# A diffusion trunk on one core: late modulation vectors moved from TensorE to VectorE, and relu with square of the lower blocks of quadrant pairs moved from ScalarE to one VectorE operation

## The edit

1. `BY_ROWS` holds 0 alone, so late vectors 11 to 21 are made by `late` on VectorE as well. TensorE loses for each of them 8 row products and a turn, VectorE loses the copy and gets three row sums with their accumulator reads, and SP waits for `proj_used` ahead of the loads into those slots. The end of `merge` has fewer small additions. `DVE_LINKS` counts waits of VectorE on itself.
2. Relu and square of the lower block of a pair leave ScalarE. VectorE does both in one operation, max(x, 0) * x on 128x640, right behind its last sum of the pair; it waits for its own sum and for ScalarE's square of the upper block.

```diff
--- before.py
+++ after.py
@@ -47,7 +47,7 @@
 BRANCHES = (1, 2, 0, 3)
 N_FLOW = 22
 PACK = 4
-BY_ROWS = (0, *range(11, N_FLOW))
+BY_ROWS = (0,)
 N_TURN = len(BY_ROWS) + N_EARLY // PACK
 B_GATE = N_WIN
 B_OUT = B_GATE + N_GATE + N_LATE
@@ -142,7 +142,7 @@
 TWO_PI_LO = 2 * math.pi - TWO_PI_HI
 ROUND = 12582912.0
 
-DVE_LINKS = 270
+DVE_LINKS = 303
 ACT_LINKS = 23
 
 
@@ -536,7 +536,7 @@
         op_low_in = signal("quadrant_operand_low_ready", 6 * (PAIRS - WHOLE))
         prod_done = signal("quadrant_product_ps", 7 * (PAIRS - WHOLE))
         quad_in = signal("quadrant_sums_taken", 5 * (PAIRS - WHOLE))
-        hid_relu = signal("hid_relu_and_first_products_kept", 2 * WHOLE + 4 * (PAIRS - WHOLE))
+        hid_relu = signal("hid_relu_and_first_products_kept", 2 * WHOLE + 3 * (PAIRS - WHOLE))
         hid_square = signal("hid_square", 32)
         hid_high = signal("hid_high", 32)
         hid_ready = signal("hid_ready", 32)
@@ -583,7 +583,7 @@
             return quad_in.nth(l, 5 * (p - WHOLE) + i)
 
         def relu_in(l, p, i):
-            return hid_relu.nth(l, 2 * WHOLE + 4 * (p - WHOLE) + i)
+            return hid_relu.nth(l, 2 * WHOLE + 3 * (p - WHOLE) + i)
 
         def whole_at(l, j):
             return block_done.nth(l, mlp_at(j) + 1)
@@ -2562,9 +2562,6 @@
 
             def lower_half(l, p, following=None):
 
-                act.wait_ge(*quadrant_in(l, p, 5))
-                a(hid_sq[:, 1], hid_sq[:, 1], ACT.Relu).then_inc(hid_relu.sem, 1)
-                hidden_square(l, 2 * p + 1, relu_in(l, p, 4))
                 if following:
                     first_product(l, following)
                 hidden_high(l, 2 * p + 1)
@@ -3338,12 +3335,12 @@
                         .then_inc(merged_ready.sem, 1)
 
                 dve.wait_ge(*turned_ps.nth(l, len(BY_ROWS)))
-                by_vector = ((1, BY_ROWS[1]), (N_FLOW, N_LATE))
+                by_vector = ((1, N_LATE),)
                 for i, j in by_vector:
                     row = mod[:, N_EARLY + i:N_EARLY + j, 0]
                     last = v.tensor_tensor(row, row, late_rest[:, i:j], ALU.add)
                 link(last)
-                for i, j in (*by_vector, (0, 1), (BY_ROWS[1], N_FLOW)):
+                for i, j in (*by_vector, (0, 1)):
                     rows = slice(N_EARLY + i, N_EARLY + j)
                     src = mod[:, rows]
                     if i in BY_ROWS:
@@ -3468,6 +3465,10 @@
                 prepare("S2")
                 dve.wait_ge(*product_done(l, p, 7))
                 v.tensor_tensor(lower[:, 0:HALF], lower[:, 0:HALF], q_r, ALU.add).then_inc(quad_in.sem, 1)
+                dve.wait_ge(*quadrant_in(l, p, 5))
+                dve.wait_ge(*hid_square.nth(l, 2 * p + 1))
+                v.scalar_tensor_tensor(out=lower, in0=lower, scalar=0.0, in1=lower, op0=ALU.max, op1=ALU.mult)\
+                    .then_inc(hid_square.sem, 1)
                 prepare("A22", "S4")
 
             def mlp(l):
```

## The computation

```python
mod = (cond @ w_ada[l] + b_ada[l]).reshape(1, 6, D)          # 6 * 1024 numbers per condition, two conditions
sh_a, sc_a, gt_a, sh_m, sc_m, gt_m = mod[0]
h = rmsnorm(x, norm_mix_w[l]) * (1 + sc_a) + sh_a
z = h @ w_in[l]                                               # inputs of four branches and four merge gates
# branches: latent attention (A), gated DeltaNet (B), long convolution (C), differential attention (D)
merged = sum(sigmoid(z_gate[n]) * (branch[n] @ w_branch[l, n]) for n in range(4)) @ w_out[l]
x = x + gt_a * merged
h = rmsnorm(x, norm_mlp_w[l]) * (1 + sc_m) + sh_m
x = x + gt_m * (square(relu(h @ mlp_w1[l])) @ mlp_w2[l])      # 4096 hidden channels
```

## Baseline

| | |
|---|---|
| median of 3 runs | 2658.83 us (2657.46 to 2659.66) |
| the profiled execution, its own time | 2661.06 us |
| its span, first to last instruction | 2659.2 us |
| busy share of the span | PE 96%, PEld 90%, DVE 58%, ACT 37%, POOL 26% |
| granted TensorE clock, mean | 0.994 of full speed |
| chain that ended last | PE 79%, DVE 10%, ACT 5%, issue 3% |

### Its profile

How to read it: one execution, slowest core, us unless ns; L and a number is a source line. 1 busy time by engine, 2 the same in 40 slices (tenths; PEclk the granted TensorE clock), 3 DMA queues, 4 the chain that set the end, 5 groups by cost and what they waited for, 6 DMA issues and landing times.

```text
span 2659.2 us, 54007 instructions
## 1 busy us (share of the span) xinstructions
PE 2559.3 (96%) x23060; PEld 2391.8 (90%) x23060; DVE 1530.1 (58%) x2505; ACT 972.3 (37%) x1583; POOL 693.0 (26%) x527
## 2 busy tenths in 40 slices
PE   7998999999999999999999989999999998999998
PEld 6888887989899899999988888889898998999997
DVE  6667625556685726345485675355566957355364
ACT  4251044334422625244342511343344226254352
POOL 2322132332343120220333311223323431211202
PEclk9999999999999999999999999999999999999999
DMA  8110023533343222323331100144332422222222
GB/s 323 40 48 4 3 68 110 158 110 114 102 150 105 80 80 97 105 93 104 138 134 33 41 3 12 61 143 136 115 110 97 161 82 72 73 79 79 81 72 79
DMA packets 74569, 245.59 MB, mean 92 GB/s; under 512 B 8932, under 2 KB 21396, under 8 KB 73184
## 3 DMA queue, kind: packets, MB, share of 16 engines
q1 hardware_dynamic: 71264, 220.32, 24.5%
q0 software_dynamic: 3072, 21.86, 2.2%
HBM read 227.56 MB, written 14.59 MB: 91 GB/s over the span
## 4 chain that ended last, share of the span: by engine, by line
PE 79%; DVE 10%; ACT 5%; issue 3%; DMA 1%; POOL 1%; SPq 0%; DVEq 0%; ACTq 0%; POOLq 0%
PE ps_dense L1068 29%; PE ps_dense L1076 14%; PE ps_dense L1991 5%; PE ps_aux L1068 5%; PE ps_dense L1757 3%; PE ps_dense L1995 2%; PE ps_aux L1521 2%; PE ps_dense L1838 1%; PE ps_aux L1814 1%; PE ps_aux L1507 1%; PE ps_dense L1826 1%; DVE rs L3143 1%; PE ps_aux L1473 1%; ACT flow L2535 1%; ACT w_high L2525 1%
## 5 line engine op out<-in xcount | busy, mean ns | idle before, releaser
L880 POOL TENSOR_TENSOR w_low<-w_ring,w_high 128x256 fp32r<-128x256 f32 (+1 forms) x338 | 536.6, 1605 | 1407.9 <-ACT w_high L2141 1396.3
L2141 ACT ACTIVATE w_high<-w_ring 128x1024 fp32r<-128x1024 f32 x198 | 210.0, 1061 | 365.8 <-PE ps_dense L1068 260.5
L1068 PE MATMUL ps_dense<-z_both,w_high 128*128 128x320 f32 x2048 | 312.4, 310 | 0.0
L1068 PEld LDWEIGHTS ps_dense<-z_both,w_high 128*128 128x128 f32 x2048 | 302.6, 188 | 2.1 <-issue 1.6
L1076 PE MATMUL ps_dense<-h_high,w_high 128*128 128x320 f32 x1024 | 240.7, 316 | 8.0 <-DVE x_res L3165 3.5
L3309 DVE SCALAR_TENSOR_TENSOR x_res<-ps_dense,mod,x_res 128x320 f32<-128x320 f32 (+2 forms) x192 | 72.6, 433 | 292.3 <-PE ps_dense L1068 292.3
L1076 PE MATMUL ps_dense<-h_high,w_low 128*128 128x320 f32 x1024 | 233.1, 309 | 0.0
L1076 PE MATMUL ps_dense<-h_low,w_high 128*128 128x320 f32 x1024 | 232.5, 308 | 0.0
L1068 PE MATMUL ps_dense<-h_high,w_high 128*128 128x320 f32 x864 | 203.8, 317 | 9.4 <-ACT h_high L2188 5.3
L1068 PE MATMUL ps_dense<-h_low,w_high 128*128 128x320 f32 x864 | 188.9, 310 | 0.3 <-DVE h_low L2697 0.3
L1076 PEld LDWEIGHTS ps_dense<-h_high,w_high 128*128 128x128 f32 x1024 | 168.3, 188 | 15.4 <-issue 13.2
(11 more groups left out here) (523 smaller groups left out, 5108.0 us busy)
## 6 DMA issues: line engine op xcount, KB each, us to landing
w_ring<-in_w_mlp SPq DMA_DIRECT2D x128, 512.0 KB, 3.6
w_ring<-in_w_late SPq DMA_DIRECT2D x64, 640.0 KB, 4.0
w_ring<-in_w_gate SPq DMA_DIRECT2D x64, 512.0 KB, 5.4
w_ring<-in_w_in SPq DMA_DIRECT2D x48, 512.0 KB, 3.2
w_ring<-in_w_out SPq DMA_DIRECT2D x16, 512.0 KB, 3.4
w_ring<-in_w_early SPq DMA_DIRECT2D x16, 512.0 KB, 3.3
arena<-in_w_early SPq DMA_DIRECT2D x3, 2048.0 KB, 18.2
arena<-in_dft POOLq DMA_DIRECT2D x2, 2944.0 KB, 12.8
```

Source lines behind the costliest of these rows:

```text
L880: last = g.tensor_tensor(w_low[:, n % 2, k:k + step], ring[:, slot, k:k + step, :], w_high[:, n % 2, k:k + step].bitcast(F32), ALU.subtract)
L1068: last = mm(out[:, s, 0:HALF], w_[:, par_, k, :], x_[:, k, s * HALF:(s + 1) * HALF], start=first, stop=final)
L2141: a(w_high[:, n % 2], ring[:, j, 0:KC, :], ACT.Copy).then_inc(w_high_in.sem, 1)
```

## On the chip

The edit cost 0.76% of the run time.

The changed kernel takes 2682.06 us (median of 4 runs, 2681.35 to 2682.72), the kernel before 2659.24 us beside it (4 runs, 2657.46 to 2661.87). The ratio is 1.0076, 95% interval 1.0062 to 1.0091. The change makes the kernel 0.6 to 0.8% slower, as forecast (2679.5 us). In the changed kernel the lines that matter here are numbered 3 lower on VectorE (row sums L3140, maxima L3184, combination L3205, low parts of weights L3425, `hidden_low` L3394, first sum L3452, last sum L3467); the new operation is L3470. ScalarE's lines up to L2560 and TensorE's keep their numbers.

A forecast was written before the change was run, and what follows sets the result against it. TensorE, busy 96%, was taken as the bound, paced in full branch D steps by VectorE's second maxima. Pairs +17.4 and flow stage +3.3 us sum to +20.7 us, median 2679.5 us, range 2665 to 2686; chance 0.62.

The forecast's parts named there:

- Rows off TensorE: Flow stage: each row vector costs TensorE 1.07 us, 22 in all, 23.5 us, nearly all eaten by VectorE's place in the path.
- relief is paid out: Rival, flow stage: second maxima not held by the row sum, each vector gives back 1.07 us, 2652.7 us; chance 0.07.
- Context steps: Flow-stage steps 9, 14 and 19, on the context tile: TensorE gets back about 1.1 us in each.
- The row sum beside GpSimd: Full branch D step: 1024-column sum takes 1.27 us plus 0.41 beside GpSimd's subtractions, making the step 0.32 us longer.
- The rival without a collision: Flow stage: the row sum gets in ahead of GpSimd's subtractions, the stage gives -5 us, 2671 us; chance 0.17.
- The flow stage added up: Per layer: seven full steps +2.2, steps 9 and 10 +1.6, steps 14 and 19 -2.2; +3.3 us in both layers.
- a sign of being wrong: Flow stage: the prediction is wrong if steps of branch D get shorter by more than half a microsecond.
- Step 10: First flow-stage step of branch D, counted from 0: together with step 9 +1.6 us, bounds 1.1 to 2.0.
- The sign that the prediction named: Flow stage: steps of branch D stay within 0.7 us of their old length though TensorE has 1.07 us less to do.
- Relu and square: MLP stage: the operation on VectorE delays each of 20 pairs by 0.87 us, +17.4 us, bounds 13 to 20.4.
- the later of the two predecessors: Rival, MLP stage: ScalarE's square ends last, its 1.5 us less covers the 0.87, pairs cost nothing, 2662 us; chance 0.07.
- more than 0.87 per pair: Rival, MLP stage: later loads, 1.02 per pair and the collision at its upper bound give 2688 us; chance 0.07.

The follow-up runs named there:

- e4: Kernel before with only the rows moved to VectorE, the 1024-column row sum behind the second maxima from vector 11's step on; ratio 0.9945, 14.6 us less.
- e1: Kernel before with only the eleven vectors moved to VectorE as row sums, relu and square staying on ScalarE; ratio 0.9994, 2662.1 us beside 2663.75.
- e7: Kernel before with only vectors 15, 16, 20 and 21 (steps 13, 14, 18, 19) moved to VectorE, relu and square staying on ScalarE; ratio 0.9988.
- e2: Kernel before with only the lower block's relu and square moved to VectorE as one operation, rows staying on TensorE; ratio 1.0063, 16.8 us more.
- e6: Kernel before with the rows moved to VectorE except vector 12 (step 10), relu and square staying on ScalarE; ratio 0.9987.

## Review

### Why the prediction was right, and where it missed

*What bounds the stages.* It had said that VectorE's place for the second maxima paces a full step, and that the values follow them by 2.39 us. After, it is 2.39 us again. For the kernel before, "paced" was too strong. These are the full step behind that of the earlier trace rows, before, and the one that answers to it, after:

```profile
669.46:683.12 13.66, 13.66 (x118) 12.78 (x117) 9.35 (x18) 6.48 (x14) 3.75 (x5) 1.00 0.32 107
673.63:687.65 14.02, 12.59 (x98) 12.12 (x99) 12.15 (x23) 6.47 (x14) 4.72 (x5) 1.00 0.33 104
```

Before, TensorE is busy all through by the profile, and its wait of 0.19 us for the copy is no longer than its waits for "issue". There TensorE's own work and the chain from the maxima ended together. Only with the change, with TensorE busy for 12.59 of 14.02 us, does VectorE's place set the pace alone. So the work taken off TensorE came back as waiting. e4 shows the contrary case: with the maxima first, TensorE ends last, and the full steps are shorter than before.

*Rows off TensorE and TensorE's relief.* The 23.5 us were said to be eaten in the flow stage. e1 puts part 1 at -0.15 to +0.04%, and 21.2 us of new waiting stand at L1838. The rival "relief is paid out" (2652.7 us) fell for the change, by the reason that the prediction gave: the row sum ends too late for the scores. Once the sum stands behind the maxima (e4) part 1 does gain 14.6 us.

*Context steps.* Forecast -1.1 us each, measured -1.2 (9, 14 and 19); e7 shows two of them without the rest.

*The row sum beside GpSimd.* Forecast 1.27 + 0.41, measured 1.80 from its start to that of the maxima. The rival without a collision falls: in the full steps of branch D after, in both layers, the sum took 1.75 to 1.76 us. The Trainium skill, SBUF — State Buffer, section "Who interferes with whom", says that whichever of two such instructions comes second waits until the first is through, which here means for the rest of one of GpSimd's quarters, 0.75 us at most. The trace agrees: GpSimd had begun 0.26 us ahead, so 0.49 us of its first quarter were left, and the extra is 0.53. The trace of before shows the same at another size, in the merge stage, where GpSimd's subtraction is one instruction:

```profile
775.48 2.41 POOL L880 TENSOR_TENSOR w_low<-w_ring,w_high 128x1024 fp32r<-128x1024 f32 x1
775.59 3.39 DVE L3143 SCALAR_TENSOR_TENSOR w_ring<-w_ring,con_and_par 128x1024 f32<-128x1024 f32 x1
```

Here 2.30 us of it were left, and the row sum took 3.39 - 1.23 = 2.16 longer. In the other order, in the earlier trace rows, the sum stands first and takes 1.23, though a subtraction begins at 745.78, 0.39 us behind it, and that one takes 3.09 us for 2.41. No experiment moved GpSimd's work away from the sum.

*The flow stage added up: this is the step that missed.* Forecast were seven full steps at +0.32 us, and +3.3 us for both layers; the two stages together grew by 0.4. Steps 12, 16 and 17 took +0.36 to +0.37, steps 11 and 15 +0.79 and +0.54, as the term said in kind. But steps 13 and 18 got shorter, by 0.58 and 0.62. Their second maxima are those of the context tile, short ones, so the delay that the steps ahead had built up at the values is given back there. The term counted both as full steps. It should have been five steps at +0.4 to +0.5 less two at 0.6, +0.8 to +1.2 per layer where 2.2 stood. The prediction had also named a sign of being wrong, steps of branch D shorter by more than half a microsecond, and steps 13 and 18 show it: of their 0.6 us, e7 gives 0.15 to 0.17 as a gain of their own and the rest as given back.

*Step 10.* Forecast +1.6 us together with step 9, measured -1.22 + 2.84 = +1.62. The clock had no part in that sum, and after it was at 0.52 for 3.4 us here, in layer 0, as well:

```profile
599.70:603.00 3.30, 1.60 (x8) 1.14 (x9) 2.57 (x6) 2.82 (x5) 1.00 (x2) 0.97 0.00 0
603.00:606.40 3.40, 3.40 (x15) 3.27 (x13) 2.57 (x4) 1.49 (x4) 2.98 (x3) 0.52 0.02 5
```

It cost step 10 nothing on top, since ScalarE's copy ended last even so:

```profile
605.70 0.69 ACT L2398 ACTIVATE arena<-ps_dense 128x640 f32<-128x640 f32 x1
...
606.47 1.07 PEld L1838 LDWEIGHTS ps_dense<-arena 128*64 128x64 f32 x20 [0.19 <-ACT arena L2398]
```

Layer 1 settles it. There the same step ran at 1.00 throughout, and the values waited 1.73 us for the copy (two windows, then the row of the values):

```profile
1929.60:1932.90 3.30, 1.55 (x8) 1.08 (x9) 2.58 (x6) 2.87 (x5) 0.95 (x2) 1.00 0.00 0
1932.90:1936.30 3.40, 2.04 (x15) 1.77 (x13) 3.37 (x6) 1.43 (x4) 3.04 (x3) 1.00 0.00 0
```

```profile
1936.40 1.07 PEld L1838 LDWEIGHTS ps_dense<-arena 128*64 128x64 f32 x20 [1.73 <-ACT arena L2398]
```

Step 10 is 16.47 us there, the same. The clock most likely shows a step later: VectorE's gate product, which waits for L1757, begins 2.60 us behind the second maxima in layer 0 and 1.47 in layer 1, and step 11 is 14.43 against 14.01. These 0.42 us are the difference between the +0.41 and the -0.03 of the two flow stages. In e4 the copy comes earlier and TensorE ends last; at the full clock its loads there would have taken about 1.5 us less (an estimate from 3.3 us in layer 0 and 1.84 in layer 1 of after), so the clock can account for about half of the 2.8 us that step 10 is longer, and the first sums ahead of the maxima are the likely rest; no run shows them apart. The sign that the prediction named, steps of branch D within 0.7 us of their old length, was missed by step 10, for which its own sum had said 1.47 + 1.68 - 0.42 = 2.73, and by step 11 of layer 0.

*Relu and square.* Forecast 0.87 us per pair and +17.4 us in all; measured 0.87 in the rows and 8.37 + 8.68 = 17.05 us in the stages, and e2 gives 1.0048 to 1.0078, 13 to 21 us. (The stage of layer 1 holds two stretches at the lower clock, at 2258 and 2480 us, which before has not; that of layer 0 ran at 1.00 in both.) The waits of TensorE grew by 15.4 us in the list, in 21 places for 16, some of them 0.8 to 1.0 us, below the 1.2 that the prediction had named. The rivals fall: ScalarE was not the later of the two predecessors (it idles 2.27 us), and more than 0.87 per pair is not seen.

*The sum.* 20.7 us forecast, 17.4 us in the stages that the change touches. The first timing gave 0.76%, 20 us, the second 0.64%, 17 us; the profiled span of the first holds 4.0 us from other stages. That the first timing met 20.7 us so closely is in part luck: the flow term was 2.9 us too high, and the 4.0 us made up for it.

### What to carry to other kernels

Ask of moved work not how busy the engine is that takes it, but what stands behind it in that engine's queue and who waits for that: the same row sums turned TensorE's relief into 21 us of waiting when they stood ahead of the maxima and left a gain of 14.6 us behind them, and the same relu cost 17 us ahead of three short instructions and, with ScalarE's order matched to it, nothing behind them. An engine that is relieved gives time back only as far as nothing else ends last in its place; ScalarE's 1.5 us per pair was worth nothing, while one line of its order was worth 0.17%. And when a pattern of steps is priced, price the odd step of each run apart, since delays that pile up in the long ones are given back in it.

### What the hardware showed besides

- GpSimd and VectorE slow each other down, and the one that begins second is slowed, in the rows shown, by about what the other's instruction has left: a 1024-column row sum takes 1.23 us where it begins first, 1.36 to 1.76 in the full steps of after and e4 beside four 128x256 subtractions (which in the step shown take 3.98 us together for 3.01), and 3.39 behind one of 128x1024.
- After a stretch in which TensorE was busy for half the time (1.5 to 1.6 of 3.2 to 3.3 us, step 10 in e4 and after), its granted clock was 0.51 to 0.52 for about 3.4 us, and twelve weight loads (L1757) that take 1.84 us at the full clock in layer 1 took 3.3 us. In e6, where it was busy for 3.69 of 3.80 us at that point, the clock stayed at 1.00. But in layer 1 of after it stayed at 1.00 too, behind a stretch busy for 1.55 of 3.30 us, so these rows do not say when the clock falls.
- One VectorE operation of max and multiply with the same 128x640 operand twice lasts 0.82 to 0.83 us, as long as a subtraction of that size (0.82).
